# Four modulation chunks moved from a gated linear attention into the delta rule of a six-layer block

### What does this kernel compute?

```python
cond = jax.nn.silu(c)
for i in range(DEPTH):                       # DEPTH = 4, D = 1024
    mod = (cond @ w_mod[i] + b_mod[i])[:, None, :]          # 3 * D columns
    shift, scale, gate = jnp.split(mod, 3, axis=-1)
    h = rms_norm(x, norm_pre_g[i]) * (1.0 + scale) + shift
    ...                                      # mixer: GLA for i = 0 and i = 3
    x = x + gate * rms_norm(o, norm_post_g[i])
...
for i in range(DEPTH_2):                     # DEPTH_2 = 2
    mod = (jax.nn.silu(c) @ w_mod[i] + b_mod[i])[:, None, :]      # 6 * D columns
    mod_c = (jax.nn.silu(c_ctx) @ w_mod[i] + b_mod[i])[None, None, :]
    sh_m, sc_m, gt_m, sh_f, sc_f, gt_f = jnp.split(mod, 6, axis=-1)
    ...

def step(s, inp):                            # the delta rule, chunk by chunk, in both directions
    u_i, w_i, qk_i, qd_i, kd_i, gl_i = inp   # u, w come from the inverse of a triangular matrix
    v_new = u_i - jnp.einsum('bhck,bhkv->bhcv', w_i, s)
    o_i = jnp.einsum('bhck,bhkv->bhcv', qd_i, s) + jnp.einsum('bhcs,bhsv->bhcv', qk_i, v_new)
    s = s * gl_i[..., None, None] + jnp.einsum('bhck,bhcv->bhkv', kd_i, v_new)
    return s, o_i
```

### What does the change do?

Four sides move from the second GLA, which keeps one, to the delta rule, which has ten. There the first still stands before step 0; each of the others, one in each of steps 0 to 8, is cut in two: its first half (columns n0 to n0 + 511) runs after the step's second key-query products, its second half at the step's end, after the fold of the side before. The side's PSUM bank is kept out of the rotation between the two halves. The weight loads that take the slots of a side's halves wait for the decay rows of the step after next, in every step.

```diff
-SIDES_BEGIN, SIDES_GLA, SIDES_SGU, SIDES_FOX, SIDES_GDN = 2, {0: 6, 3: 5}, 0, 5, 6
+SIDES_BEGIN, SIDES_GLA, SIDES_SGU, SIDES_FOX, SIDES_GDN = 2, {0: 6, 3: 1}, 0, 5, 10
...
         if before in gdn_sides_at:
-            n = gdn_sides_at.index(before) // 2 * 2 + 2
+            n = max(gdn_sides_at.index(before) // 2, 1) + 1
             if n < STEPS:
-                sp.wait_ge(*decay_in[0].of((D_, "rows", n)))
+                sp.wait_ge(*decay_in[n % 2].of((D_, "rows", n)))
...
+    def pe_chunk_half(pe, b):
+        n = sided["pe"]
+        mod, n0 = SIDES[n]
+        if b == 0:
+            pe.wait_ge(*A.of("cond"))
+            K.keep(pe, ("side", n))
+        ps = K.at[("side", n)]
+        c, where = pe_take(pe, "w_mod" if mod < 4 else "w_mod_2", 0, KT, n0 + b * NMAX, NMAX)
+        pe_weights_ready(pe, c, 0)
+        for k in range(KT):
+            j = k % 4
+            done = pe.e.matmul(ps[32 * j:32 * j + 32, :], cond_at(mod, k, b), where[k][0], start=b == 0 and k < 4,
+                               stop=b == 1 and k >= 4)
+        done.then_inc(*B.put(*([("side", n)] if b else []), ("weights", c)))
+        if b:
+            sided["pe"] = n + 1
+            K.let_go()
...
-    gdn_side = lambda n: n % 2 == 1 and n // 2 + 1 < SIDES_GDN
+    gdn_side = lambda n: n + 1 < SIDES_GDN
...
             pe_kq(pe, n, 1)
+            if gdn_side(n):
+                pe_chunk_half(pe, 0)
             pe_e2(pe, n, 1)
...
                 pe_s(pe, n - 1)
                 pe_o(pe, n - 1)
-            pe_side(pe, gdn_side(n))
+            if n < SIDES_GDN:
+                pe_fold(pe)
+            if gdn_side(n):
+                pe_chunk_half(pe, 1)
```

### What did one profiled run look like?

How to read it: one execution, slowest core, us unless ns; L and a number is a source line. 1 busy time by engine, 2 the same in 40 slices (tenths; PEclk the granted TensorE clock), 3 DMA queues, 4 the chain that set the end, 5 groups by cost and what they waited for, 6 DMA issues and landing times.

```text
span 3241.9 us, 54142 instructions
## 1 busy us (share of the span) xinstructions
PE 3035.6 (94%) x23156; PEld 2451.2 (76%) x23156; DVE 1591.5 (49%) x2693; ACT 1194.9 (37%) x2161; POOL 263.7 (8%) x354
## 2 busy tenths in 40 slices
PE   7989998999999899989988899999999988989998
PEld 4767887756777687778865688888887866778886
DVE  3256445435433656666656553432327266653444
ACT  4314435446441465433344452111114335642121
POOL 1020020000002000033320000000000101000000
PEclk9999999999999999978889999999999989999999
DMA  6284222270325521232220013211121241033231
GB/s 217 78 302 143 78 86 79 92 287 12 109 82 182 187 94 69 88 118 87 102 72 1 27 40 79 78 66 65 53 77 54 77 87 45 8 98 104 88 108 65
DMA packets 175065, 306.54 MB, mean 95 GB/s; under 512 B 19286, under 2 KB 40599, under 8 KB 174569
## 3 DMA queue, kind: packets, MB, share of 16 engines
q1 hardware_dynamic: 147008, 278.51, 25.7%
q0 software_dynamic: 3776, 12.97, 1.4%
q10 hardware_dynamic: 24041, 11.60, 1.4%
HBM read 294.90 MB, written 6.80 MB: 93 GB/s over the span
## 4 chain that ended last, share of the span: by engine, by line
PE 72%; DVE 14%; ACT 8%; DMA 2%; issue 2%; POOL 0%; ACTq 0%; DVEq 0%; SPq 0%; POOLq 0%
PE psum L427 17%; PE psum L428 17%; PE psum L429 17%; PE psum L960 3%; PE psum L585 3%; PE psum L2392 2%; DVE small L1124 2%; PE psum L979 2%; ACT feat L694 2%; DVE weights_r L371 2%; DVE arena L877 1%; PE psum L2382 1%; DVE x_lat L880 1%; PE psum L994 1%; PE psum L2482 1%
## 5 line engine op out<-in xcount | busy, mean ns | idle before, releaser
L371 DVE TENSOR_TENSOR weights_r<-weights,weights_r 128x2048 fp32r<-128x2048 f32 (+1 forms) x166 | 361.1, 2195 | 503.6 <-ACT weights_r L362 503.4
L427 PE MATMUL psum<-feat_r,weights_r 128*128 128x512 f32 (+1 forms) x1536 | 537.6, 350 | 11.0 <-DVE feat_r L724 4.9
L427 PE MATMUL psum<-weights_r,feat_r 128*128 128x512 f32 (+2 forms) x1344 | 525.5, 391 | 12.7 <-DVE weights_r L371 8.9
L428 PE MATMUL psum<-feat_r,weights_r 128*128 128x512 f32 (+1 forms) x1536 | 535.6, 349 | 0.0
L429 PE MATMUL psum<-feat_r,weights_r 128*128 128x512 f32 (+1 forms) x1536 | 534.7, 348 | 0.0
L362 ACT ACTIVATE weights_r<-weights 128x2048 fp32r<-128x2048 f32 (+1 forms) x166 | 302.8, 1845 | 628.0 <-DMA weights<-in_w_ffn_gate 200.7
L428 PE MATMUL psum<-weights_r,feat_r 128*128 128x512 f32 (+2 forms) x1344 | 519.6, 387 | 0.0
L429 PE MATMUL psum<-weights_r,feat_r 128*128 128x512 f32 (+2 forms) x1344 | 519.4, 386 | 0.0
L427 PEld LDWEIGHTS psum<-feat_r,weights_r 128*128 128x128 f32 x1536 | 292.4, 190 | 55.6 <-issue 5.5
L429 PEld LDWEIGHTS psum<-feat_r,weights_r 128*128 128x128 f32 x1536 | 292.3, 190 | 36.8
L428 PEld LDWEIGHTS psum<-feat_r,weights_r 128*128 128x128 f32 x1536 | 292.5, 190 | 36.2
(11 more groups left out here) (492 smaller groups left out, 4129.0 us busy)
## 6 DMA issues: line engine op xcount, KB each, us to landing
weights<-in_w_mod SPq DMA_DIRECT2D x48, 2048.0 KB, 12.8
weights<-in_gla_w_in SPq DMA_DIRECT2D x24, 1024.0 KB, 7.2
weights<-in_w_ffn_gate SPq DMA_DIRECT2D x20, 1024.0 KB, 7.1
weights<-in_w_ffn_up SPq DMA_DIRECT2D x20, 1024.0 KB, 5.1
weights<-in_w_ffn_down SPq DMA_DIRECT2D x20, 1024.0 KB, 7.0
weights<-in_fox_w_in SPq DMA_DIRECT2D x16, 1024.0 KB, 7.0
weights<-in_sgu_w_in SPq DMA_DIRECT2D x12, 1024.0 KB, 6.5
weights<-in_gla_w_out SPq DMA_DIRECT2D x8, 1024.0 KB, 6.6
```

The source lines that it names most:

```text
L371: dve.e.tensor_tensor(WEI_r[:, s * SLOT:s * SLOT + n], WEI_t[:, s * SLOT:s * SLOT + n], WEI_r[:, s * SLOT + HALF:s * SLOT + HALF + n].bitc ...
L427: pe.e.matmul(ps, lh, rh, start=first, stop=False)
L428: pe.e.matmul(ps, lh, rl, start=False, stop=False)
```

### How long did it take before?

| what | before |
|---|---|
| median of 3 runs (lowest to highest) | 3234.86 us (3222.88 to 3247.17) |
| the profiled execution, and its span | 3243.7 us, 3241.9 us |
| TensorE busy | 3035.6 us, 94% |
| VectorE busy | 1591.5 us, 49% |
| ScalarE busy | 1194.9 us, 37% |
| the chain that ended last | TensorE 72%, VectorE 14%, ScalarE 8%, DMA 2%, issue 2% |
| line 585 (products of a side) in that chain | 3% |

### Faster or slower?

Slower: a run takes 0.94% more time than it did.

| what | before | after |
|---|---|---|
| median of 5 runs each (lowest to highest) | 3241.14 us (3222.88 to 3247.17) | 3269.0 us (3267.01 to 3271.13) |
| ratio, 95% interval | | 1.0094 (1.0074 to 1.0114) |
| span of the profiled execution | 3241.9 us | 3268.4 us |
| TensorE busy | 3035.6 us, 94% | 3038.8 us, 93% |
| delta rule, first product to last output product | 312.0 us | 338.8 us |

The change costs 28 us by the medians, 0.9%. Where it arises is read from landmarks in the two timelines. The turn that ends the second GLA starts at 1105.42 us before and at 1103.15 us after, where that mixer's pair products begin at 1030.12 and 1029.80 us: the GLA gives 1.9 us. The delta rule's first products start 3.7 us earlier than before (1369.9 and 1366.2 us), its last output products 23.1 us later (1681.9 and 1705.0 us). So the delta rule alone grew by 26.8 us.

What follows compares the result with a forecast made beforehand. VectorE was taken to set the pace of the second GLA's levels, TensorE to be busy almost throughout the delta rule. 3235 - 5 + 18 - 20 gave about 3228, moved to 3231 us for clock doubt, between 3200 and 3266.

Steps and rivals of the forecast that it cites:

- The step that failed: Delta rule: slow steps follow the 4 MB load, clock 0.50; two separate halves of 2 MB may leave no such stall.
- The clock: Delta rule: if half of the slow steps go, five pairs of steps save about 20 us, cancelling the added products.
- the 3.4 us that it states for a pair with two sides: Delta rule: two 17.8 us steps with two sides would take 44.8 us, 3.4 us less than the mean pair.
- The products: Delta rule, TensorE busy almost throughout: four more sides at 4.6 us each cost 18 us.
- The GLA: Second gated linear attention: four sides leaving give about 8 us, less the output weights' split moved into levels; 5 us saved.
- The strongest way to the other side: Delta rule: TensorE stalls every step, 18 us stay plus some 25 us half-clock work; about 3273 us; slower by over 1%: 0.15.

### Why was the prediction wrong?

It forecast no change, 3231 us within 3200 to 3266 us; measured were 3269.0 us, 0.94% above the kernel before. The sum was minus 5 us in the GLA, plus 18 us of products in the delta rule, minus 20 us because half of the slow, low-clock steps would go.

**The step that failed: two separate halves of 2 MB would leave no stall, and the clock would so pay 20 us back.** Against the kernel before nothing was paid back. The main cause of the slower time is that the four moved sides cost the delta rule both their own work and the stops and half-clock time that their loads bring: it grew by 26.8 us (312.0 to 338.8 us). About 19 us of that are the sides' own products and folds, which is the difference of the two kernels' stages when the loads are cut (288 and 307 us). The other 8 us are loads: each of steps 0 to 8 now carries 4 MB of them. With the loads of the delta rule's sides cut to 32 KB, the changed kernel took 3236.41 us (ratio to before 0.9997) and the kernel before 3222.5 us (0.9948). So the loads cost the changed kernel 0.97%, 31 us, and the kernel before 0.52%, 17 us: the move adds 14 us there, by the intervals some 3 to 26 us, and 8 us by the stages of the profiled executions, where a gain of 20 us was forecast. This gap of 28 to 34 us is most of the miss. By the ratios a load of 2 MB costs about 1.9 us in both kernels (31 us for 17 loads, 17 us for 9). With half of the products of the nine sides in steps 0 to 8 left out and all loads kept, so that the product work was about that of before, the kernel still took 3257.17 us, ratio 1.0060: the added work alone is not the cost.

How the loads do it is read from the traces. At the end of a burst (376 GB/s from 1540 to 1545 us) TensorE stops for 4.01 us in the middle of a loop that has no wait in it, and then runs at 0.50 of its clock for 9 us. Over the stage the stops put to issue, in which TensorE waits for nothing that the profile's waits show, rise from 17.3 to 25.0 us, in 16 stops each, and all of TensorE's idle time from 27.6 to 39.9 us. By the packets of the instruction queue these stops are waits for instructions: the 4.01 us one ends 1.56 us after such a packet is done, which had started 7.25 us after the one before it, and all 93 stops of 0.5 us or more in this stage, over the traces of eight kernels, end 1.2 to 1.7 us after such a packet. The instruction queue moved 182 packets of 2.98 MB in all, and TensorE has 23,156 products and as many weight loads. The Trainium skill, page "Perfetto Trace Analysis", section "The 4-stage abstract model", says that an instruction has 64 bytes; by that, an estimate, TensorE's 46,312 make 2.96 MB, which agrees with the queue's 2.98 MB.

All six stops of 2 us or more in the changed kernel begin while a transfer of 1.2 MB or more runs: five under a side's weights, and one of 2.68 us, up to 1669 us, under 1248 KB of a spilled projection that is read back. With the side loads cut, the stops fall to 10.3 us in the changed kernel and to 7.1 us in the kernel before, and of the changed kernel's 10.3 us, 2.93 us are that last stop. How a burst makes a packet late is not shown, since the trace has no time at which a packet was asked for, and some short stops stand where no burst runs. Issuing each 2 MB load as two transfers in turn took the ratio from 1.0094 to 1.0076, within the interval, and left the stops at 24.9 us, so it is not merely the peak rate that matters.

**The clock.** The step had some truth: the half-clock time of the stage fell from 119 to 108 us although the stage grew. But the 20 us rest on one fast step of 17.8 us as the pace of every step without a stall: two such steps with one side make 40.2 us, against 48.2 us in the mean, and half of that difference over five pairs is 20 us (the 3.4 us that it states for a pair with two sides does not lead there). With the loads cut, two steps with one side took 44.7 us in the kernel before, against 48.7 us: taking the loads away gives 4.0 us a pair, as much as was forecast for taking half of the slow steps away with the loads kept. The clock was then still at half for 69 us of the stage, and TensorE waited more for VectorE. In the changed kernel the loads cost 16.8 us of TensorE's busy time and 15.2 us of idle time, in the kernel before 23.4 us and 0.6 us: the move saved 6.6 us of the one and added 14.6 us of the other.

**The products: right.** 18 us were forecast. Without loads the two kernels differ by 19 us in the delta rule and by 14 to 16 us in all.

**The GLA: right in kind, too high.** 5 us were forecast and the trace shows 1.9 us. The levels run at VectorE's pace, and the 4.60 us split of the output weights did move among them. There it stands at 1039 us on VectorE's path, and TensorE waits 9.55 us for the next level. Four of the level products behind it take 2.6 to 2.8 us each instead of the 0.69 us of later ones; in the kernel before three did.

**The strongest way to the other side** was named with 3273 us, "stalls in every step instead of every second one". The time came near it, at 3269.0 us, but in part by luck: it put 38 us on a kernel of 3235 us, and the change added 28 us to one of 3241 us. The stops are not more frequent (12 of 0.5 us or more in each of the two traces, in most steps of both) but longer, and the 25 us that it took for half-clock work are 8 to 14 us by the runs with the loads cut.

**What the cut in halves does.** In the changed kernel it isn't at fault. With all ten sides whole at their steps' ends the kernel took 3307.11 us, ratio 1.0178. So four more sides in the delta rule, whole, cost 58 us and not the 18 us of their products, and the halves won 27 us of it back, more than the 20 us forecast: the price of the move was too low, for the sum had no term for the loads that come along. The stage's stops put to issue are 40.0 us without the halves and 25.0 us with them, and its half-clock time is 180 us and 108 us; in the changed kernel's windows the clock is back at full from about the mid-step half on. That run changes both the place of the products and the size of the bursts, so which of the two saves more is not shown. With six sides in halves, packed into steps 0 to 4, and nothing moved, the time was 3251.07 us, ratio 1.0039; whether the packing or the cut costs these 13 us stays open.

### What carries over to other kernels?

Work moved beside another stage takes its loads along: price them by that stage's own stops and clock, not only by the engine time of the products. In a stage of many short products a fast stretch is no forecast of the mean, since even with the side loads cut the clock stood at 0.88 and 0.89. When an engine stops in a loop without waits, look at the packets of its instruction queue. Filler work for TensorE did better here in pieces, one of them in mid-step behind the usual stop, than whole at the end.

### What did the runs show of the hardware?

- TensorE stopped for up to 4.01 us inside a loop of 16 products with no wait. In the kernel before such stops put to issue make 7.1 us of the delta rule with its side loads cut and 17.3 us with them whole; in the changed kernel 10.3 us and 25.0 us.
- Each of the 93 stops of 0.5 us or more that are put to issue in this stage, over eight traces, ended 1.2 to 1.7 us after a packet of the instruction queue was done. The six stops of 2 us or more in the changed kernel began while a large transfer was running.
- Serial transfers of 1 MB at some 230 GB/s left as much stop time (24.9 us) as full bursts (25.0 us), with less time at half clock (87 us against 108 us).
- A busy TensorE does not mean a full clock: in the run with six sides in halves TensorE was busy 19.99 of 20 us, between 1590 and 1610 us, at a granted clock of 0.50, mostly with the delta rule's small products.
